# Experts' first product in 12 of 32 groups: two matmuls for three, and the halves added on GpSimd

### What is the reference?

```python
experts = jnp.take_along_axis(cand_i, pos, axis=-1)
gates = jax.nn.softmax(top_s, axis=-1)
u = expert_down[experts]
vv = expert_up[experts]
act = jax.nn.gelu(jnp.einsum("thkd,td->thk", u, hb, preferred_element_type=jnp.float32), approximate=False)
return jnp.einsum("thk,thkd->td", (gates * act).astype(vv.dtype), vv)
```

### What was edited?

In groups 0 to 11 each 128-column block of a unit takes two matmuls: low weights by high activations into the first 256 columns of a PSUM bank, and high weights by both activation parts into all 512 columns. Each block so has a bank of its own, and a group fills four. ScalarE copies the four banks to SBUF in two instructions, GpSimd adds the right half of each to the left, and ScalarE applies Gelu to the sum some ten units later than before. TensorE waits for the copies, not for Gelu, before it uses the banks again. The additions are placed between GpSimd's scatters.

```diff
+        def sum_and_cross(pe, bank, w, k, start, stop):
+            pe.matmul(bank[:, 0:S], w[1], x_hi[:, k, :], start=start, stop=False, skip_group_check=True)
+            return pe.matmul(bank.rearrange("p (a t) -> p a t", a=2), w[0], x_both[:, :, k, :], start=False, stop=stop,
+                             skip_group_check=True)
...
+        SPLIT = 12
+        act_parts = [at(O_R + (59 + 8 * i) * S, 4, 2 * S) for i in range(3)]
+        gelu_unit = lambda c: min(8 * c + 22, 8 * SPLIT + 9) if c < SPLIT else 8 * c + 11
...
+                def add_halves(c):
+                    pool.wait_ge(s_taken, 2 * c + 2)
+                    v = act_parts[c % 3]
+                    pool.tensor_tensor(v[:, :, 0:S], v[:, :, 0:S], v[:, :, S:2 * S], ALU.add).then_inc(s_sum, 1)
+                add_halves(0)
+                add_halves(1)
...
+                        if added < SPLIT and c == 7 * (added - 1) // 2:
+                            add_halves(added)
+                            added += 1
                         pool.indirect_dma_start(
...
                 for c in range(DG):
                     if c >= 2:
-                        pe.wait_ge(s_G, c - 1)
+                        if c - 2 < SPLIT:
+                            pe.wait_ge(s_taken, 2 * (c - 1))
+                        else:
+                            pe.wait_ge(s_G, c - 1)
...
+                            if c < SPLIT:
+                                mm = sum_and_cross(pe, ps[:, c % 2 * 4 + m, :], [w[:, ms] for w in parts], k,
+                                                   k == 0, k == KT - 1)
+                                continue
                             for i, (a, b) in enumerate(((0, 0), (0, 1), (1, 0))):
...
+                def take(c, half):
+                    act.wait_ge(unit_used, used_value(g0 + KT * c + 7))
+                    act.copy(act_parts[c % 3][:, 2 * half:2 * half + 2, :],
+                             ps[:, c % 2 * 4 + 2 * half:c % 2 * 4 + 2 * half + 2, :]).then_inc(s_taken, 1)
...
                 def gelu(c):
-                    act.wait_ge(unit_used, used_value(g0 + KT * c + 7))
+                    if c < SPLIT:
+                        act.wait_ge(s_sum, c + 1)
+                    else:
+                        act.wait_ge(unit_used, used_value(g0 + KT * c + 7))
...
+                gelu_at = {gelu_unit(c): c for c in range(DG - 1)}
                 for u in range(KT * DG):
                     split_hi(act, n0 + u // UPC, g0 + u, u % UPC, 0)
-                    if u % 8 == 3 and u > 8:
-                        gelu(u // 8 - 1)
-                    if u % 8 == 4 and u > 8:
-                        store(u // 8 - 1)
+                    if u in gelu_at:
+                        gelu(gelu_at[u])
+                    if u - 1 in gelu_at:
+                        store(gelu_at[u - 1])
+                    if 8 < u < 8 * (SPLIT + 1) and u % 8 in (3, 4):
+                        take(u // 8 - 1, u % 8 - 3)
```

More of the change, by code:

```diff
@@ L219, in atr @@
             return v.rearrange("p (a b) -> p a b", b=shape[1]) if len(shape) == 2 else v
+        x_both = atr(O_X_HI, 2 * KT * S).rearrange("p (a k t) -> p a k t", a=2, k=KT)
         x_hi, x_lo = atr(O_X_HI, KT, S), atr(O_X_LO, KT, S)
@@ L1820, in build @@
         s_rd = (s_rd0, s_rd1)
+        s_taken, s_sum = sem("experts_banks_copied"), sem("experts_summed")
         s_late, s_gate, s_gt, s_gtc, s_grow = (sem(n) for n in (
@@ L1835, in _ @@
                 pool.wait_ge(s_tok, 1)
+                def add_halves(c):
[4 more added lines that the diff above has]
+                add_halves(1)
                 pool.wait_ge(s_cleared, 64)
+                added = 2
                 for hd in range(NH):
@@ L1924, in _, with products @@
             def _(act):
+                def take(c, half):
+                    act.wait_ge(unit_used, used_value(g0 + KT * c + 7))
+                    act.copy(act_parts[c % 3][:, 2 * half:2 * half + 2, :],
+                             ps[:, c % 2 * 4 + 2 * half:c % 2 * 4 + 2 * half + 2, :]).then_inc(s_taken, 1)
+                def products(c):
+                    if c < SPLIT:
+                        return act_parts[c % 3]
+                    return psf[:, c % 2 * 1024:(c % 2 + 1) * 1024].rearrange("p (m t) -> p m t", t=S)
                 def gelu(c):
-                    act.wait_ge(unit_used, used_value(g0 + KT * c + 7))
+                    if c < SPLIT:
+                        act.wait_ge(s_sum, c + 1)
+                    else:
+                        act.wait_ge(unit_used, used_value(g0 + KT * c + 7))
                     if c:
                         act.wait_ge(s_st, 16 * c)
-                    tiles = psf[:, c % 2 * 1024:(c % 2 + 1) * 1024].rearrange("p (m t) -> p m t", t=S)
+                    tiles = products(c)
                     first = act.activation(G[:, 4 * c:4 * c + 4, 0:P], tiles[:, :, 0:P], ACT.Gelu)
```

### What does the profiler show before the change?

The page is one execution under the profiler, slowest core; times in us unless marked ns, Lnnn a source line. Parts: engine busy times, 40 slices in busy tenths (PEclk is TensorE's granted clock), DMA queues, the critical chain, the costliest instruction groups (busy, mean ns, idle before and its releaser), DMA issues. The chain is left out here.

```text
span 1615.9 us, 26400 instructions
## 1 busy us (share of the span) xinstructions
PE 1566.0 (97%) x10328; PEld 1407.0 (87%) x10328; DVE 1171.3 (72%) x2251; ACT 883.6 (55%) x1518; POOL 261.3 (16%) x212
## 2 busy tenths in 40 slices
PE   7999899999999999999999999999999999999998
PEld 7977778999999999988888888897888787899987
DVE  6876866899897777666776777657886766654664
ACT  6774454555545545555555555546555745464453
POOL 1023000066767674000000000110000000000000
PEclk9999999999999999999999999999999999999999
DMA  9944844477777666576777666554443223555552
GB/s 351 372 156 126 324 163 130 152 209 214 210 188 200 174 177 161 198 251 237 252 295 279 243 234 247 174 195 147 154 145 121 100 78 109 179 157 183 183 183 105
DMA packets 136529, 313.41 MB, mean 194 GB/s; under 512 B 28416, under 2 KB 29016, under 8 KB 126936
## 3 DMA queue, kind: packets, MB, share of 16 engines
q1 hardware_dynamic: 102120, 285.34, 52.5%
q10 hardware_dynamic: 15360, 24.75, 4.3%
q0 software_dynamic: 18928, 1.66, 2.6%
HBM read 293.02 MB, written 18.69 MB: 193 GB/s over the span
## 5 line engine op out<-in xcount | busy, mean ns | idle before, releaser
L302 PE MATMUL ps<-parts,parts 128*128 128x512 f32 (+1 forms) x4992 | 961.8, 354 | 12.2 <-DVE parts L292 8.4
L302 PEld LDWEIGHTS ps<-parts,parts 128*128 128x128 f32 x4992 | 814.5, 189 | 147.2 <-DVE parts L292 11.7
L287 ACT CAST parts<-lead 128x512 fp32r<-128x512 f32 x940 | 578.9, 621 | 582.3 <-PE ps L302 385.7
L292 DVE TENSOR_TENSOR parts<-lead,parts 128x512 fp32r<-128x512 f32 x940 | 640.8, 689 | 339.3 <-ACT parts L287 326.2
L1884 PE MATMUL ps<-parts,parts 128*128 128x256 f32 x3072 | 378.0, 284 | 4.0 <-DVE parts L292 4.0
L1884 PEld LDWEIGHTS ps<-parts,parts 128*128 128x128 f32 x3072 | 370.9, 192 | 5.2 <-DVE parts L292 5.0
L1843 POOL DMA_INDIRECT gate_table<-mem x128 | 217.3, 1698 | 127.9 <-issue 73.3
L486 POOL DMA_DIRECT2D gate_rows<-mem x1 | 0.6, 594 | 377.0 <-DVE mem L2220 377.0
L378 PE MATMUL ps<-lead,mem 128*128 128x128 f32 (+3 forms) x289 | 38.2, 285 | 12.7 <-POOL lead L705 5.8
L378 PEld LDWEIGHTS ps<-lead,mem 128*128 128x128 f32 (+3 forms) x289 | 33.8, 141 | 17.8 <-issue 6.8
L2160 DVE TENSOR_TENSOR parts<-mem,parts 128x1024 fp32r<-128x1024 f32 x32 | 39.0, 1219 | 0.5 <-ACT parts L1958 0.5
(11 more groups left out here) (364 smaller groups left out, 1066.9 us busy)
## 6 DMA issues: line engine op xcount, KB each, us to landing
lead<-in_peer_expert_down SPq DMA_DIRECT2D x64, 1024.0 KB
lead<-in_peer_expert_up SPq DMA_DIRECT2D x64, 1024.0 KB
lead<-in_w_in SPq DMA_DIRECT2D x50, 1024.0 KB
lead<-in_w_ffn_in SPq DMA_DIRECT2D x22, 1024.0 KB
mem<-in_w_ada SPq DMA_DIRECT2D x29, 512.0 KB, 6.2
lead<-in_w_ffn_out SPq DMA_DIRECT2D x11, 1024.0 KB
lead<-in_w_ada SPq DMA_DIRECT2D x8, 1024.0 KB
gate_table<-mem SPq DMA_DIRECT2D x4, 2048.0 KB, 17.7
```

Of the source, the lines that this page charges most:

```text
L287: act.copy(w_hi[g % BUFFERS], st.words(n, u * UNIT, UNIT)).then_inc(hi_ready, 1)
L292: dve.tensor_tensor(w_lo[g % BUFFERS], st.words(n, u * UNIT, UNIT), w_hi[g % BUFFERS].bitcast(F32), ALU.subtract).then_inc(lo_ready, 1)
L302: mm = pe.matmul(o, lhs[a], rhs[b], start=start and i == 0, stop=stop and i == 2, skip_group_check=True, **kw)
```

### How fast was the old version?

| | us |
|---|---|
| median of 3 runs | 1616.95 (1616.72 to 1618.83) |
| profiled execution, its own time | 1617.64 |
| its span in the trace | 1615.9 |
| TensorE busy | 1566.0 (97%) |
| VectorE busy | 1171.3 (72%) |
| ScalarE busy | 883.6 (55%) |
| GpSimd busy | 261.3 (16%) |
| first expert product (L1884), first to last matmul | 286.9 to 687.1 |

### What was expected?

TensorE was taken to set the pace in groups 0 to 11; its 9.6 us saving, perhaps 13, was cut to about 7 us by VectorE as second limit, giving 1610 us, range 1604 to 1616.5.

### Did it help?

Run time went up by 1.3%.

The changed kernel takes 1639.45 us (median of 6 runs, 1636.21 to 1643.71) against 1617.22 us for the kernel before (6 runs): a ratio of 1.0131, 95% interval [1.0115, 1.0147], about 21 us slower. The profiled execution took 1638.27 us, with a span of 1636.4 us.

A forecast was written before the change was run, and what follows sets the result against it.

The forecast's parts named there:

- VectorE becomes a second limit with no slack: Groups 0 to 11: VectorE also limits the pace, 1.43 us per unit against 1.50, about 7 us saved over 96 units.
- so a delay of 15 to 25 us is hidden: GpSimd's scatters, delayed by sums and waits for copied banks, stay hidden: they ended at 629 us, 50 us before wanted.
- the strongest way to the other side: GpSimd additions slow VectorE or hold ScalarE at a Gelu: 1 us per group, 12 us, about 1622 us; slower 0.11.
- 0.025 us times 384, or 9.6 us, perhaps 13: TensorE, groups 0 to 11: two matmuls (0.351 us) for three (0.376 us); 13 if weight load holds the short one.
- Nothing after group 11 changes: Work behind groups 0 to 11 stays as before, so what is saved there should reach the kernel's end.
- it has room: ScalarE: two more copies of 1024 elements per group, about 2.1 us, fit beside 15 us busy in 25.

### Why was the prediction wrong?

**The main cause.** The change makes the kernel 21 us slower, chiefly because GpSimd's twelve additions, 2.7 us each, read SBUF while VectorE subtracts the low parts of the weights. A VectorE subtraction, with two operands in SBUF, that meets an addition lasts until about 0.55 us after its end: in groups 1 to 11 the subtractions went from a mean of 683 to 907 ns, and VectorE, which had been busy for 22 to 24 of 25 us, could not make up for it, so that TensorE waited 16.2 us for them where it had waited 0.6. With the additions cut to one column in 256 the ratio to the kernel before fell from 1.0131 to 1.0014; with the additions alone put into the kernel before it was 1.0120; with GpSimd writing zeros there instead, which reads nothing, it was 1.0007, with the subtractions at their old 683 ns. The Trainium skill ("SBUF — State Buffer", section "Who interferes with whom") states that a VectorE instruction with two SBUF inputs contends with a GpSimd instruction that reads SBUF, not with one that only writes it. The three runs agree with that.

**"VectorE becomes a second limit with no slack", at 1.43 us per unit.** The forecast was that VectorE, with no slack, would hold the units of groups 0 to 11 at 1.43 us instead of 1.50, a gain of 7 us. That it had next to no slack was right, but this was counted against the time that TensorE was thought to save, and not against what GpSimd would do to VectorE: the groups took 155.1 us, 1.62 us per unit. The 1.50 was wrong too. The units had taken 1.45 us, so that even 1.43 would have saved some 2 us and not 7; with the additions cut to a column they took 1.45 again.

**That a sum per group on GpSimd costs nothing but a delay of its scatters, "so a delay of 15 to 25 us is hidden".** This is the step that failed. The additions were costed as time on an engine that has plenty, and only the scatters behind them were looked at; in the sum they stood at nothing. Those indeed stayed hidden: they ended at 684.9 us instead of 629.4, more than twice the delay forecast, and still ahead of the end of the stage at 707.6. The cost fell on the neighbour. The prediction did name it, that the additions slow VectorE, as the strongest way to the other side, but priced the stall at 1 us per group and gave "slower" a chance of 0.11; the subtractions lost 21.9 us in all, 1.8 us per addition, and the kernel about 19 us, 1.6 us per addition.

**"0.025 us times 384, or 9.6 us, perhaps 13" for TensorE.** This is what two matmuls, one of 256 and one of 512 columns, were to save over three of 256. The pair was sized well (0.351 us; 0.350 measured), the three matmuls that it replaces badly (0.376 us). The 0.125 us for one came from dividing a timeline piece of 30 matmuls, 3.76 us, by 30. Such a piece ends with the full 0.28 us of its last matmul, while the next could start about 0.12 us after it: (3.76 - 0.28) / 29 is 0.120. The count over a long full stretch, 418 in 50 us, gives 0.1196. So the pair saves about 0.009 us and not 0.025, 3.5 us in all. With the additions cut to a column and Gelu moved, the kernel was 3.6 us faster than before; part of that is a higher granted clock in those executions (0.995 against 0.993), since in the trace the experts' first product was only 0.4 us shorter. By an estimate from these counts, even a change free of side effects would have ended at about 1613.5 us.

**"Nothing after group 11 changes".** Wrong where the two orders of work meet. The last Gelu of the new kind and the first of the old kind stood two units apart, with a store between them that ScalarE waited 4.8 us for; 33 matmuls fewer were done in 10 us. Moving the Gelu of the twelve groups seven units forward took the kernel from 1.0131 to 1.0097 of the time before, and the experts' first product from 420.7 to 417.4 us. This loss came only together with the additions: with these cut to a column, ScalarE waited 2.1 us at the same place and TensorE was not idle at all.

**ScalarE: "it has room".** Right in the main: its two copies per group took 1.01 us each (2.1 us for both was forecast), and with both per group and Gelu from SBUF still there, but the additions cut to a column, TensorE waited 4.5 us for subtractions in place of 16.2. The kernel before had 0.6; how the rest divides between ScalarE's new work and TensorE's faster pace was not tried.

Seen by the length of the experts' first product in the traces: 400.2 us before, 420.7 with the change, 400.9 with the additions cut to a column, 399.8 with Gelu moved as well. So nearly all of the loss goes with the additions, the stall where the orders meet included, and TensorE's remaining waits use up most of what the pair of matmuls saves.

### What carries over to other kernels?

Work given to an idle GpSimd is not free when it reads SBUF and VectorE is nearly full of instructions with two SBUF operands: price it as VectorE's time, up to the whole length of each GpSimd instruction. GpSimd work that only writes was far cheaper here (in the kernel before, the experts' first product took 403.8 us with it, 417.2 with the additions and 400.2 without either), but not free. Take the pace of pipelined matmuls from a count over a long stretch with no idle time, on both sides of a comparison; a gain of 2 or 3% per unit dies of a small mistake in either. Where an old and a new order of work meet, look at the distance between the two steps that share a buffer. And when a gain of a few microseconds is left, compare the granted clocks of the executions before explaining it.

### What did the runs show of the hardware?

- Additions of 128 x 1024 elements on GpSimd took 2.4 to 3.0 us, where VectorE takes 1.2 us for two SBUF operands of that size. Each of the twelve held one VectorE instruction until it was done. Subtractions of 0.68 us took 1.95 to 4.10 us beside them and ended about 0.55 us after the addition. The longest had started 0.56 us ahead of the recorded start of a 2.98 us addition and ended 0.56 us behind its end; why one that starts first is held was not tried, and recorded spans of GpSimd are rough.
- Instructions with one operand differ. MAX8 and FIND_INDEX8 kept their 0.28 us beside the additions. A copy of 64 integers per partition to float32 (0.20 us) took 3.40 us beside an addition and 2.79 us beside a GpSimd write of zeros, and a product of 32 elements by a constant (0.27 us) 2.37 us and 1.50 us.
- Scatters issued by GpSimd beside the subtractions did not lengthen them (683 ns in the kernel before).
- Merging two of three matmuls with the same weights into one of 512 columns saved 0.009 us of 0.359: with 256 columns a matmul came every 0.120 us, with 512 every 0.226 us, so little of a short one's time was there to be saved.
